# Experts written out, a rearranged closing norm, and the second chunk's decays moved ahead in a two-layer hybrid decoder step

### What does this kernel compute?

```python
# layer 0, mixer: chunked gated delta rule, per chunk of tokens
decay = exp(where(causal, gcum_i - gcum_j, -inf))
A = where(strict, (kb @ k.T) * decay, 0)              # kb = k * beta
u_val, w_cum = solve(eye + A, [v * beta, kb * exp(gcum)])
attn = (q @ k.T) * decay
q_dec, k_dec = q * exp(gcum), k * exp(gcum_last - gcum)
vnew = u_val - w_cum @ S
o = q_dec @ S + attn @ vnew
S = S * exp(gcum_last) + k_dec.T @ vnew
...
# layer 1, feed-forward: top 2 of 8 experts
for e in range(N_EXP):
    gu = x @ w_gu[e]                                  # (1024, 2*3584)
    y = y + combine[..., e:e+1] * ((silu(gu[..., :F]) * gu[..., F:]) @ w_down[e])
x = layer_norm(ALPHA * x + y, ln2_g, ln2_b)           # the last step, D_MODEL = 1024
```

### What does the change do?

The loop over experts 0 to 6 becomes a Python loop on SyncE, ScalarE, VectorE and TensorE, so that the code of all eight is written out. In the eighth, the six additions of picked rows go from six consecutive units to every fourth unit from 17 on, and the last hidden rows are turned one unit earlier on TensorE and ahead of the last unit's split on the other two. The closing norm no longer takes its statistics from BatchNorm instructions: the last addition into the rows also sums them, ScalarE squares the centred rows with a sum, and VectorE multiplies the centred rows by the gain meanwhile; then one pass scales and shifts. In the delta rule, chunk 1's gate products come ahead of chunk 0's last products, and its decays (`decays`) follow chunk 0's last level on VectorE, into X instead of attnT. Chunk 1's key rows, scores and query scaling move from ahead of its levels into levels 4, 5 and 6.

```diff
 
 
 EARLY = 6
+KTOK_AT, QK_AT, QS_AT = 4, 5, 6
 OUTER_AT = [(0, 3), (0, 4), (0, 5), (0, 6), (1, 2), (1, 3)]
 OUT_BANKS = (0, 1, 6, 2, 3, 4, 5, 7)
 PROJ_B = list(range(4, 2 * GB)) + list(range(4))
@@ -171,22 +172,22 @@
             break
         if lay == 0:
             for n in range(TT):
-                for i in range(2):
-                    add(("gb", n, i), i)
-                for i in range(2):
-                    add(("bb", n, i), 2 + i)
-                add(("gcol", n), 4)
-                for i in range(2):
-                    add(("kk", n, i), 5 + i)
-                for i in range(2):
-                    add(("qk", n, i), (7, 4)[i])
                 if n == 0:
                     for i in range(2):
+                        add(("gb", n, i), i)
+                for i in range(2):
+                    add(("bb", n, i), (2, 0)[n] + i)
+                for i in range(2):
+                    add(("kk", n, i), (5, 2)[n] + i)
+                if n == 0:
+                    for i in range(2):
+                        add(("qk", n, i), (7, 4)[i])
+                    for i in range(2):
                         add(("sread", i), i)
+                    for i in range(2):
+                        add(("ktok", n, i), 2 + i)
                 for i in range(2):
-                    add(("ktok", n, i), 2 + i)
-                for i in range(2):
-                    add(("xinit", n, i), 5 + i)
+                    add(("xinit", n, i), (5, 6)[n] + i)
                 if n == 0:
                     add(("sgate",), 7)
                     for i in range(2):
...
@@ -205,6 +206,9 @@
                     if (n, s) in OUTER_AT:
                         for i in range(2):
                             add(("outer", OUTER_AT.index((n, s)), i), 6 + i)
+                    if n and s in (KTOK_AT, QK_AT):
+                        for i in range(2):
+                            add(("ktok" if s == KTOK_AT else "qk", n, i), 6 + i)
                     if s > 1:
                         for i in range(2):
                             add(("XTt", n, s, i), 4 + i)
@@ -213,6 +217,9 @@
                 if n:
                     for i in range(2):
                         add(("wT", n, i), 6 + i)
+                else:
+                    for i in range(2):
+                        add(("gb", 1, i), 6 + i)
                 for i in range(2):
                     add(("vnew", n, i), i)
...
         x_sent = nc.dram_tensor("x_sent_rows", [(NE + 1) * CAP, D], F32, kind="Internal").ap()
         y_sent = nc.dram_tensor("y_sent_rows", [(NE + 1) * CAP, D], F32, kind="Internal").ap()
-        stats = place(3, 2, 6, base=r0 + 206)
         mv = place(3, 2, base=r0 + 242)
...
                 expert_unit(0, None, u, u)
-            with sp.Fori(0, NE - 1) as e:
+            for e in range(NE - 1):
...
                 act.wait_ge(sig("diff_ready"), n + 1)
-                act.activation(attnT, attnT, ACT.Exp).then_inc(sig("decay_exp"), 1)
+                act.activation(attnT, X if n else attnT, ACT.Exp).then_inc(sig("decay_exp"), 1)
                 for i in range(2):
-                    free(act.activation(pair(Y, i), take(act, "gb", n, i)[:, 0:3 * P], ACT.Exp), "gb", n, i)
+                    free(act.activation(pair(AmT, i), take(act, "gb", n, i)[:, 0:3 * P], ACT.Exp), "gb", n, i)
                     bank, before = bank_of[("gb", n, i)]
                     act.wait_ge(bank_free[bank], before + 1)
...
                 for off in range(first, UNITS - 2):
                     after_unit(t, off)
+                    if off == UNITS - SPLITS - 1:
+                        hidden_T(t, NG - 1)
                     if off + SPLITS < UNITS:
                         unit_hi(t, off + SPLITS)
-                hidden_T(t, NG - 1)
 
             for n in range(2):
                 free(act.activation(xe_rows[:, 512 * n:512 * n + 512], take(act, "first", n), ACT.Copy), "first", n)
             gathered_hi(0)
             for off in (SPLITS, SPLITS + 1):
...
+            for e in range(NE - 1):
                 for off in range(2, UNITS + 2):
                     after_unit(e, off)
...
                 np_ = P if tt < 2 else NS
-                act.wait_ge(sig("fin_var"), n + 1)
-                act.activation(rs3[0:np_, tt:tt + 1], mv[0:np_, tt, 1:2], ACT.Sqrt, bias=eps_ln[0:np_, :]).then_inc(sig("fin_root"), 1)
+                act.wait_ge(sig("fin_mean"), n + 1)
+                step(act.activation(squares[0:np_, :], acc[0:np_, tt, :], ACT.Square, bias=mv[0:np_, tt, 1:2], accum_out=rs3[0:np_, tt:tt + 1]))
+                act.activation(rs3[0:np_, tt:tt + 1], rs3[0:np_, tt:tt + 1], ACT.Sqrt, bias=eps_ln[0:np_, :], scale=1.0 / D).then_inc(sig("fin_root"), 1)
             for n, tt in enumerate((0, 1, 2)):
...
@@ -1519,25 +1528,53 @@
                     free(tt_(half, half, take(dve, "outer", h, n).rearrange("p (b v) -> p b v", b=4), ALU.add), "outer", h, n)
                 settle("state_new", ("outer", h, 0), ("outer", h, 1))
 
-            for n in range(TT):
-                chunk = slice(n * P, (n + 1) * P)
-
-                src = take(dve, "gcol", n)
+            def decays(n):
+
+                src = take(dve, "gb", n, 0)[:, 3 * P:3 * P + 2 * H]
                 dve.tensor_copy(tok_g, src[:, 0:H])
-                free(dve.tensor_copy(tok_b, src[:, H:2 * H]), "gcol", n)
+                step(dve.tensor_copy(tok_b, src[:, H:2 * H]))
                 for i in range(2):
                     gbp = take(dve, "gb", n, i)[:, 0:3 * P].rearrange("p (h t) -> p h t", h=3)
                     dve.tensor_copy(glast[:, 3 * i:3 * i + 3], gbp[:, :, P - 1])
-                bank, before = bank_of[("gcol", n)]
-                dve.wait_ge(bank_free[bank], before + 1)
                 for i in range(2):
                     gbp = take(dve, "gb", n, i)[:, 0:3 * P].rearrange("p (h t) -> p h t", h=3)
                     for h in range(3):
-                        ins = dve.tensor_scalar(attnT[:, 3 * i + h, :], gbp[:, h, :], tok_g[:, 3 * i + h:3 * i + h + 1], 0.0, ALU.subtract, ALU.min)
+                        ins = dve.tensor_scalar((X if n else attnT)[:, 3 * i + h, :], gbp[:, h, :], tok_g[:, 3 * i + h:3 * i + h + 1], 0.0, ALU.subtract, ALU.min)
                 step(ins)
                 dve.sem_inc(sig("diff_ready"), 1)
                 step(tt_(tok_kd, glast, tok_g, ALU.subtract))
                 dve.sem_inc(sig("tok_ready"), 1)
+
+            def score_decay(n):
+
+                step(tt_(attnT, attnT, causalT.unsqueeze(1).to_broadcast([P, H, P]), ALU.mult))
+                for i in range(2):
+                    free(tt_(pair(attnT, i), pair(attnT, i), take(dve, "qk", n, i)[:, 0:3 * P], ALU.mult), "qk", n, i)
+
+            def scale_queries(n):
+
+                chunk = slice(n * P, (n + 1) * P)
+                dve.wait_ge(sig("q_scale"), n + 1)
+                bank, before = bank_of[("qk", n, 1)]
+                dve.wait_ge(bank_full[bank], before + 1)
+                step(tt_(qkv[:, 0:H, chunk], qkv[:, 0:H, chunk], AmT, ALU.mult))
+                dve.sem_inc(sig("q_scaled"), 1)
+
+            def key_rows(n):
+
+                dve.wait_ge(sig("tok_exp"), n + 1)
+                if n:
+                    step(tt_(tok_beg, tok_b, tok_eg, ALU.mult))
+                for i in range(2):
+                    src = take(dve, "ktok", n, i)[:, 0:3 * P].rearrange("p (h t) -> p h t", h=3)
+                    ins = tt_(kdec[:, 3 * i:3 * i + 3, :], src, tok_kd[:, 3 * i:3 * i + 3].unsqueeze(2).to_broadcast([P, 3, P]), ALU.mult)
+                    if n:
+                        ins = tt_(kbg[:, 3 * i:3 * i + 3, :], src, tok_beg[:, 3 * i:3 * i + 3].unsqueeze(2).to_broadcast([P, 3, P]), ALU.mult)
+                    free(ins, "ktok", n, i)
+
+            for n in range(TT):
+                if n == 0:
+                    decays(0)
 
                 dve.wait_ge(sig("decay_exp"), n + 1)
                 for i in range(2):
@@ -1553,25 +1590,14 @@
                 step(tt_(XT, AT, stage_mask[:, 0, :].unsqueeze(1).to_broadcast([P, H, P]), ALU.mult))
                 step(tt_(XT, ident.unsqueeze(1).to_broadcast([P, H, P]), XT, ALU.subtract))
                 dve.sem_inc(sig("XT_ready"), 1)
-                step(tt_(attnT, attnT, causalT.unsqueeze(1).to_broadcast([P, H, P]), ALU.mult))
-                for i in range(2):
-                    free(tt_(pair(attnT, i), pair(attnT, i), take(dve, "qk", n, i)[:, 0:3 * P], ALU.mult), "qk", n, i)
+                if n == 0:
+                    score_decay(n)
                 for i in range(2):
                     free(dve.tensor_copy(pair(X, i), take(dve, "xinit", n, i)[:, 0:3 * P]), "xinit", n, i)
                 settle("X_ready", ("xinit", n, 0), ("xinit", n, 1))
-
-                dve.wait_ge(sig("q_scale"), n + 1)
-                bank, before = bank_of[("qk", n, 1)]
-                dve.wait_ge(bank_full[bank], before + 1)
-                step(tt_(qkv[:, 0:H, chunk], qkv[:, 0:H, chunk], Y, ALU.mult))
```

(93 more changed lines are left out.)

### Where does the old version spend its time?

The page is one execution under the profiler, slowest core; times in us unless marked ns, Lnnn a source line. Parts: engine busy times, 40 slices in busy tenths (PEclk is TensorE's granted clock), DMA queues, the critical chain, the costliest instruction groups (busy, mean ns, idle before and its releaser), DMA issues.

```text
span 1754.9 us, 23216 instructions
## 1 busy us (share of the span) xinstructions
PE 1673.3 (95%) x8744; PEld 1395.6 (80%) x8745; DVE 1244.3 (71%) x1176; ACT 954.8 (54%) x836; POOL 88.7 (5%) x105
## 2 busy tenths in 40 slices
PE   7999989799999999889999999999999999999994
PEld 4688877799999778558888888888888888888873
DVE  2447764565565403458888888888888888889996
ACT  0345112333333333147777777777777777777762
POOL 3100400000000100010000000000000000000300
PEclk9999999999999998889999999999999999999997
DMA  6724102689874622549999999999999999999990
GB/s 228 228 96 155 41 25 85 237 283 317 288 222 149 227 79 91 192 149 398 378 364 394 365 372 393 370 377 385 354 395 375 365 393 362 381 384 369 390 361 27
DMA packets 217428, 484.51 MB, mean 276 GB/s; under 512 B 7606, under 2 KB 38475, under 8 KB 217315
## 3 DMA queue, kind: packets, MB, share of 16 engines
q1 hardware_dynamic: 205648, 439.99, 69.2%
q0 software_dynamic: 10880, 41.36, 6.9%
q10 hardware_dynamic: 830, 2.21, 0.3%
HBM read 452.43 MB, written 31.24 MB: 276 GB/s over the span
## 4 chain that ended last, share of the span: by engine, by line
PE 89%; DVE 6%; issue 2%; ACT 2%; DMA 0%; ACTq 0%; DVEq 0%; SPq 0%
PE ps L1965 85%; PE ps L1962 4%; DVE split_w L1295 2%; DVE sb L1295 1%; ACT split_w L1176 1%; DVE sb L1871 0%; ACT sb L1223 0%; DMA sb<-in_x_sample 0%; ACT sb L1240 0%; DVE sb L1937 0%; DVE sb L1945 0%; DVE sb L1946 0%; DVE sb L1655 0%; DVE sb L1862 0%; ACT sb L1085 0%
## 5 line engine op out<-in xcount | busy, mean ns | idle before, releaser
L1295 DVE TENSOR_TENSOR split_w<-half_slots,split_w 128x2048 fp32r<-128x2048 f32 x330 | 753.0, 2290 | 183.1 <-ACT split_w L1176 104.5
L1965 PE MATMUL ps<-split_w,split_xe 128*128 128x512 f32 x2688 | 638.5, 393 | 7.4 <-DVE split_w L1295 6.7
L1176 ACT ACTIVATE split_w<-half_slots 128x2048 fp32r<-128x2048 f32 x288 | 551.4, 1920 | 167.3 <-PE ps L1965 167.0
L1965 PEld LDWEIGHTS ps<-split_w,split_xe 128*128 128x128 f32 x2688 | 500.1, 188 | 115.8 <-DVE split_w L1295 11.6
L1965 PE MATMUL ps<-sb 128*128 128x264 f32 (+8 forms) x1976 | 416.8, 371 | 29.8 <-ACT sb L1085 4.4
L1965 PEld LDWEIGHTS ps<-sb 128*128 128x128 f32 (+4 forms) x1976 | 317.2, 190 | 119.9 <-issue 56.5
L1965 PE MATMUL ps<-split_w,split_he 128*128 128x512 f32 x1344 | 316.5, 391 | 3.0 <-DVE split_he L1295 3.0
L1965 PEld LDWEIGHTS ps<-split_w,split_he 128*128 128x128 f32 x1344 | 252.7, 189 | 56.4 <-DVE split_he L1295 4.1
L1965 PE MATMUL ps<-x_hi,split_w 128*128 128x264 f32 x896 | 164.2, 285 | 4.4 <-DVE x_lo L1295 4.4
L1965 PEld LDWEIGHTS ps<-x_hi,split_w 128*128 128x128 f32 x896 | 139.6, 190 | 4.6 <-issue 4.6
L1093 ACT ACTIVATE split_w<-half_slots 128x2048 fp32r<-128x2048 f32 x42 | 80.3, 1914 | 93.8 <-PE ps L1965 93.8
(11 more groups left out here) (239 smaller groups left out, 634.4 us busy)
## 6 DMA issues: line engine op xcount, KB each, us to landing
half_slots<-in_moe_w_gu SPq DMA_DIRECT2D x184, 1024.0 KB, 7.0
half_slots<-in_moe_w_down SPq DMA_DIRECT2D x104, 1024.0 KB, 7.4
late_half<-in_moe_w_gu SPq DMA_DIRECT2D x40, 1024.0 KB, 7.0
half_slots<-in_ffn_w_gu SPq DMA_DIRECT2D x28, 1024.0 KB, 7.5
half_slots<-in_ffn_w_down SPq DMA_DIRECT2D x14, 1024.0 KB, 6.2
sb<-in_a_w_in SPq DMA_DIRECT2D x6, 2048.0 KB, 8.4
sb<-in_w_out SPq DMA_DIRECT2D x4, 2048.0 KB, 7.9
x_sent_rows<-sb POOLq DMA_DIRECT2D x4, 2048.0 KB, 12.2
```

The lines of the kernel that those rows point to most:

```text
L1176: act.activation(split_w[:, off % SPLITS, 0, :], halves[half], ACT.Copy).then_inc(sig("unit_hi"), 1)
L1295: return dve.tensor_tensor(o, x0, x1, op)
L1965: return pe.matmul(o, l, r, start=start, stop=stop)
```

### How long did it take before?

| what | before |
|---|---|
| median of 3 runs | 1754.42 us (1753.69 to 1755.46) |
| profiled execution, its own time / span | 1756.61 / 1754.9 us |
| mean granted TensorE clock | 0.975 |
| busy: TensorE, VectorE, ScalarE, GpSimd | 1673.3, 1244.3, 954.8, 88.7 us |
| moved by DMA | 484.51 MB, mean 276 GB/s |
| chain of waits, by engine | PE 89%, DVE 6%, issue 2%, ACT 2% |
| from one turn of the expert loop to the next | 119.7 us |
| the 24 products of the two units at 1715.55 us | 5.61 us |

### What happened to the run time?

The kernel now needs 1.3% less time.

The changed kernel takes 1731.47 us (1730.03 to 1734.11, 4 runs) against 1754.14 us before: ratio 0.9867, 95% interval 0.9853 to 0.988, so 22.7 us or 1.3% faster. The profiled execution took 1730.96 us, its span is 1729.1 us. The two profiled spans differ by 25.8 us, 3.1 us more than the medians do: before, the profiled execution (1756.61 us) lay above its median.

What follows compares the result with a forecast made beforehand. TensorE was taken to set the pace through the eight experts. Gains of 4.8 + 2.0 + 2.9 + 4.5 + 0 = 14.2 us gave 1740 us, between 1732 and 1749 us.

Steps and rivals of the forecast that it cites:

- the turns of the expert loop: Expert loop: written out, six seams lose TensorE's 0.80 us wait at ScalarE's table load, 4.8 us.
- spread additions: Eighth expert: additions of picked rows on every fourth unit mostly fit VectorE's gaps, 2.0 us of 2.4.
- an earlier transposition of the last hidden rows: Tail: turning the rows one unit earlier saves TensorE's wait and slow last products, perhaps 2.9 of 3.6 us.
- the closing norm: End of kernel: six row passes and small steps, 9.2 us, with squares beside them on ScalarE; 4.5 us less.
- the delta rule's second chunk: Between the chunks: early decays save about 4 us, moved work gives it back; 0 us within 2.
- stages whose program did not change: Stages outside the change: the forecast's sum has no term for them.
- The slower rival: Written-out experts: code fetch, assumed 0.1 us on each of 252 units, loses 11 us, about 1765 us; slower 0.03.
- the narrower rival: Experts: transfers near their limit, the 4.8 and 2.0 us come to nothing, about 1747 us; no chance of its own.

### Why was the prediction right in direction and outside its range?

The forecast was 1740 us, between 1732 and 1749; measured were 1731.47 us. It added up a gain of 14.2 us: 4.8 at the turns of the expert loop, 2.0 from spread additions, 2.9 from an earlier transposition of the last hidden rows, 4.5 from the closing norm and 0 from the delta rule's second chunk. Measured were 22.7 us. The main causes, in the traces: seven waits at the expert loop's turns 7.9 us, the closing norm 4.9, the spread additions 2.7, the earlier transposition 1.0, the second chunk 0.7; these make 17.2 us. The remaining 5.5 us of the medians are not shown part by part; the traces put them into stages whose program did not change, at a higher granted clock.

Two steps of the forecast failed. It priced the loop's turn at TensorE's idle time, 0.80 us, six times, and that term was 7.9 us, not 4.8. And it put the stages whose program did not change at nothing: between the two traces the same products took 3.2 us less in each of two such stages, at a granted clock of 0.97 against 0.91 and of 0.91 against 0.90. A third term was too large, the earlier transposition with 1.0 us of its 2.9.

- **The seam: right mechanism, price too low.** Before, the looped code loaded ScalarE's table again at every turn (1.28 us), the splitting of weights came late, and TensorE stood 0.80 us. The forecast multiplied these 0.80 us by six. The period of an expert fell by 1.17 us: the 24 products behind the wait took 5.80 us, not the 5.60 of an unbroken run, and since products overlap, 0.16 us of the loss is in no idle row. And the loop's first turn, at the first expert, had such a wait too, so there were seven. With the loops alone written out the kernel took 1745.2 us against 1755.7, with the period at 118.53 us. Doing the finished rows' copy twice in the written-out code, 1.03 us more on ScalarE and no load, brought the wait back: period 119.35 us. It is ScalarE's delay that costs; about 0.1 us of the 1.17 is left for the loop's own jump.
- The Trainium skill (ScalarE activation tables: per-element evaluation and per-set limits, section "Table sets in the compiler and the runtime") says that table loads are placed per block. The traces agree: the loop's body loads once a turn, seven times in all, the straight code once, at the first expert. The Trainium skill (ScalarE: Activation LUTs, section "What ACT_TABLE_LOAD costs") gives 1283 ns and a drain of about 1380 ns more for a switch to a different set. The 1283 ns agree with the 1.28 us; a drain is not seen here, since the copy ended at 894.92 us, the load ran from 894.94 to 896.22 and the silu began at 896.23.
- **The feared fetching of straight code did not come.** The slower rival put 0.1 us on each of 252 copied units, 25 us in all. Six units took 16.36 us of products in the loop and outside it, at a DMA share above 1.0, and behind the change TensorE no longer waited for a split of weights anywhere among the experts. Nor did the narrower rival, transfers near their limit, come true: the steady run of the experts fell from 837.3 to 830.3 us while the transfers rose from 377 to 381 GB/s.
- **The closing norm: 4.9 us, near the 4.5.** From the norm's start to the end of the span it took 11.0 us instead of 16.0, so the forecast counted six passes and small steps well. From the last expert's products to the end 24.10 us became 18.50, but the further 0.7 us is a shorter pause ahead of the norm, and this pause differed between traces of the same norm (0.18 to 0.86 us with the old one).
- **Additions and last turn: 2.7 and 1.0 us, against 2.0 and 2.9.** The two together are 3.7 us in every trace with these parts. Up to 1.75 us of the 2.9 were to come from faster last products, and 5.78 us instead of 7.36 was measured. That agreement is luck: with the old order of the turn these products took 5.73 to 5.78 us in three other traces, and 7.36 only in the one that the forecast was read from, where the granted clock of this stretch was 0.89 (1.00 after). With the tail's parts alone the kernel took 1746.0 us.
- **Chunk 1: gained and given back, as forecast.** The way to its first level became 3.3 us shorter, the levels 2.6 us longer: 0.7 us net. The forecast was 0 within 2.
- **What it left out: the clock elsewhere.** The forecast took every stage with an unchanged program as fixed. The kernel before took 1744.96 us in one execution and 1760.51 in another, at mean granted clocks of 0.982 and 0.973. The whole change had 0.98 to 0.983 in seven of nine executions and then took 1729.3 to 1734.1 us; in the other two, at 0.977 and 0.978, 1736.4 and 1739.2 us. Without the second chunk's part it had 0.976 to 0.978 each time and took 1736.8 to 1739.6 us. Chunk 1's part alone gave 1750.3 us against 1755.7, of which 1.2 us lay in the chunks. So a few microseconds went with the clock, more often with chunk 1's part than without. Whether that is its shorter gaps, or only where later gaps fall in time, no run settled: which products were slow differed from kernel to kernel. At a like clock the change is worth about 16 us (before, at 0.982: 1745.0 to 1746.6 us; after, at 0.981 to 0.983: 1729.3 to 1732.0 us), near the 17.2 us of the parts. The comparison gives somewhat too little, since the change also shortens the tail, where the clock is low (0.65 over 24.10 us before) and TensorE has little to do.

### What carries over to other kernels?

A wait of a pipelined engine can cost more than the idle time that the row shows: take the difference of two periods, with and without it (here 1.17 us against 0.80). Look in a loop for work that straight code does not have, such as a table load at each turn, and compare with a stretch of the same code outside the loop, as the eighth expert was here; and count the loop's turns, its first too, not the seams between them. Read a price from more than one trace: the 7.36 us of the last products were in one of four. And where single executions spread by 15 us with the granted clock, a gain of a few microseconds in one trace, in stages that were not touched, belongs in the range of a forecast and not in its explanation.

### What did the runs show that was not expected?

The times of the kernel before go with its mean granted clock: 1745.0 to 1746.6 us at 0.982, 1751.5 to 1754.8 at 0.977 or 0.978 in nine, 1757.6 to 1760.5 only at 0.976 or below. In the profile before, the clock was low mainly in stretches in which TensorE waits often: it was 0.83 in the 78.55 us ahead of the experts' steady run, with 66.38 us of products, and 1.00 in the 837.35 us of that run, with 832.55. But it was also at its lower level, 0.50, between 288 and 292 us, where TensorE did not wait, and the 52 products there took 15.38 us instead of 13.7. The slow stretch sits in different places in different kernels, so one stretch is no proof: the 52 products were fast in the profile of the whole change without chunk 1's part, and its total was still 6.7 us longer than with it.
